# Differential attention in one layer: nine projection units of a head go between the head's own first steps, and its two prompt groups to its end

## The chip, the cores and the metric

The kernel runs as one program on 8 cores of one Trainium2 chip. Each core has its own data and there is no exchange between them. The metric is the device time of the slowest core in microseconds (us), as a median over executions. Engines: PE is TensorE, ACT is ScalarE, DVE is VectorE, POOL is GpSimd, SP is SyncE.

## What is computed

One layer of a mixer. A layer norm with a shift and a scale gives h; then two branches run on h, a differential attention over 8 heads and a retention over 8 heads; both are gated, merged, projected and normed again. The change touches the first branch and the preparation of h:

```python
h = (_layernorm(x, MOD_EPS) * (1.0 + scale) + shift)
qa, ka, va, za, qr, kr, vr, zr = split(h @ p['w_in'])
# prompt tokens: attention over their own 256 tokens, no rotation
# latent tokens: qa, ka rotated by position; keys = 256 cached + 2048 latent
s = einsum('bqhmd,bkhmd->bmhqk', q, k) * scale      # m = 0, 1
p = softmax(s, axis=-1)
w = p[:, 0] - lam * p[:, 1]
oa = einsum('bhqk,bkhd->bqhd', w, v)
oa = oa * rsqrt(mean(square(oa)) + eps) * subln_g * (1.0 - lam_init)
oa = (oa * silu(za)) @ w_pa
```

Each core takes two prompts of 256 tokens, 1024 latent tokens of its own (queries and keys) and the 1024 other latent tokens of the same request (keys and values alone): 2560 tokens, 20 tiles of 128.

## The kernel before

Four stages follow each other on every engine: start, attention, retention, output. The order inside each is written down in tables, and the engines meet only through semaphores.

**Start.** Tokens come in as 20 tiles `XT` (8 buffers), handled as ten pairs `p`. For one pair PE transposes 2 x 8 blocks (`turn(p, k)`, L528 to L539), ACT writes six of the eight blocks of `hT` and DVE two, each with scale and shift; DVE takes statistics of the two tiles four places ahead, POOL makes their root (`root`), ACT norms them in place (`norm`, L502). Behind the pairs 2 to 9 stand the projection units of head 0 (`units_behind`, `FIRST_UNITS`). SP issues the load of a tile when the tile that held its buffer has been transposed; the tables `ropeC`, `ropeS` and, on POOL's queue, four blocks of `w_mod` and the weights `WA` of head 0 go the same way.

**A unit** is one projection of 512 tokens for one head: 8 matmuls of 128x512 (or 32 of 128x128 for `v`) into PSUM bank 6 or 7, in 8 parts. q, k, v, z with number 0 are the prompt's 512 tokens; `kr`, `qr`, `v`, `z` 1 to 4 are latent tokens (3 and 4: the other 1024, keys and values alone). A head has 16 units. DVE reads each out of PSUM (`unit_read`); for `kr` and `qr` it makes two operations, and POOL two more (`rope`, L1066) before `kT` or `qT` is there; a `z` first needs a tanh on ACT (`silu_tanh`).

**Attention.** A head has 6 groups of 256 queries: groups 0 and 1 are the two prompts (one step each), 2 to 5 are latent queries (nine steps each: cached keys, then eight times 256 latent keys). In a step PE makes 4 score matmuls (`scores`, two steps ahead), ACT one exponential of 128x1024 (L879), PE 8 product matmuls (L827). At the end of a group DVE combines the two softmaxes (`fin`, L1013 to L1024; PE's next `products` waits on `o_rd` for its first five operations), POOL makes a root, DVE scales (`on`), PE transposes (`tr`, L837) and DVE writes `oagT` (L1055). `plan_attention` (L635) spreads parts of units over the 38 steps of a head, twice as many at a group's last step, and turns of `tr` between them. In head h these are the 16 units of head h+1; in head 7 they are four small ones (`gate_part`, L782). So head 0's units all stand in the start, and head 7 has none beside it.

## Time and profile before

| what | us |
|---|---|
| median of 3 runs (1160.53 to 1161.56) | 1160.53 |
| the profiled execution | 1160.23 |
| its span, slowest core (core 2) | 1159.2 |
| shortest span of a core (core 1) | 1147.4 |
| PE busy | 976.3 |
| ACT busy | 575.4 |
| DVE busy | 550.1 |
| POOL busy | 386.8 |

The trace has for every instruction an engine, a line of the kernel, a start and a duration, and for idle time what ended it. On PE the duration of one matmul overlaps the next; what counts is the distance from one start to the next. PEld are weight loads that run beside the matmuls.

### The profile page before, as it was taken

What the parts mean: (1) busy time and instruction counts of PE and PEld (TensorE: products, weight loads), DVE (VectorE), ACT (ScalarE), POOL (GpSimd) and SP (SyncE); (2) the same over time, 40 slices, a digit from 0 to 9 for tenths busy, and PEclk for the clock granted to TensorE, in tenths of its full rate; (3) what the DMA queues carried; (4) which work ended last, traced back from release to release, by engine and by line L of the source; (5) the groups of instructions that cost most, each with busy time, mean ns of one, the idle gap of its engine ahead of it and who ended that gap; (6) DMA issues with size and microseconds to landing.
All of it is one profiled execution on the core that took longest, in us unless ns stands there. A gap on an engine that the chain in (4) does not pass through costs nothing.

```text
span 1159.2 us, 26358 instructions; the slowest of 8 cores (1147.4 to 1159.2 us)
## 1 busy us (share of the span) xinstructions
PE 976.3 (84%) x9189; PEld 625.3 (54%) x9296; DVE 550.1 (47%) x1481; ACT 575.4 (50%) x838; POOL 386.8 (33%) x552
## 2 busy tenths in 40 slices
...
GB/s 175 220 253 61 110 20 19 21 20 38 19 38 20 15 25 20 38 21 38 19 20 74 2 23 34 35 34 32 36 13 6 155 120 143 109 73 123 177 155 145
DMA packets 58032, 78.24 MB, mean 67 GB/s; under 512 B 5552, under 2 KB 48304, under 8 KB 57648
## 3 DMA queue, kind: packets, MB, share of 16 engines
...
q14 instruction: 49, 0.40, 0.1%
...
## 4 chain that ended last, share of the span: by engine, by line
PE 65%; issue 10%; DVE 9%; DMA 7%; ACT 5%; POOL 4%; DVEq 0%; SPq 0%; ACTq 0%; POOLq 0%
PE PS L1498 14%; PE PS L827 11%; PE PS L768 9%; PE PS L1191 9%; PE PS L806 6%; PE PS L765 5%; DMA s_WG<-wg 3%; DMA s_wm<-w_mod 3%; PE PS L1483 3%; PE PS L1196 2%; ACT s_E L879 2%; DMA s_XT<-xs 2%; DVE s_oa L1020 1%; ACT s_onr L1303 1%; PE PS L837 1%
## 5 line engine op out<-in xcount | busy, mean ns | idle before, releaser
L879 ACT ACTIVATE s_E<-PS 128x1024 bf16<-128x1024 f32 x304 | 308.8, 1024 | 177.6 <-PE PS L806 175.1
L827 PE MATMUL PS<-s_vS,s_E 128*128 128x129 bf16 x2176 | 168.6, 220 | 13.2 <-ACT s_E L879 7.1
L827 PEld LDWEIGHTS PS<-s_vS,s_E 128*128 128x128 bf16 x2176 | 140.9, 98 | 61.0 <-issue 25.9
L768 PE MATMUL PS<-s_hTa,s_WA 128*128 128x512 bf16 x529 | 146.6, 384 | 14.0 <-DVE s_tza L982 5.0
L1100 POOL TENSOR_TENSOR s_ss<-s_ss,s_eps 128x2 f32<-128x2 f32 x48 | 9.5, 198 | 319.7 <-DVE s_o L1024 319.7
L1498 PE MATMUL PS<-s_hTa,s_WG 128*128 128x512 bf16 x375 | 91.2, 395 | 20.5 <-DMA s_WG<-wg 19.7
L806 PE MATMUL PS<-s_qT,s_kT 64*128 64x256 bf16 x1088 | 106.8, 275 | 0.0
L1191 PE MATMUL PS<-s_WR,s_hTa 128*128 128x256 bf16 x768 | 89.9, 273 | 0.0
L768 PEld LDWEIGHTS PS<-s_hTa,s_WA 128*128 128x128 bf16 x576 | 44.9, 98 | 69.3 <-issue 42.1
L1191 PEld LDWEIGHTS PS<-s_WR,s_hTa 128*128 128x128 bf16 x768 | 73.8, 98 | 7.8
L1072 POOL TENSOR_TENSOR s_rs<-s_rs,s_ropeS 128x512 f32<-128x512 f32 x48 | 61.0, 1270 | 49.0 <-DVE s_rs L990 48.8
L1498 PEld LDWEIGHTS PS<-s_hTa,s_WG 128*128 128x128 bf16 x384 | 38.7, 101 | 69.7 <-issue 28.2
L1520 ACT ACTIVATE s_ta<-PS,s_bgTh 128x512 f32<-128x512 f32 x24 | 16.5, 687 | 107.2 <-PE PS L1498 107.2
L1559 DVE SCALAR_TENSOR_TENSOR s_ta<-s_ta,PS 128x512 f32<-128x512 f32 x24 | 16.5, 688 | 108.8 <-PE PS L1498 108.3
L1616 POOL TENSOR_TENSOR s_mT<-s_ta,s_tr 128x512 bf16<-128x512 f32 x24 | 30.2, 1260 | 90.6 <-DVE s_tr L1563 90.5
L765 PE MATMUL PS<-s_WA,s_hTa 128*128 128x128 bf16 x768 | 53.0, 220 | 3.5 <-DVE s_r L991 3.5
L539 PE MATMUL PS<-s_ident,s_XT 128*128 128x128 f32 x160 | 26.3, 331 | 32.7 <-ACT s_XT L502 31.0
L765 PEld LDWEIGHTS PS<-s_WA,s_hTa 128*128 128x128 bf16 x768 | 43.7, 98 | 15.0 <-issue 14.2
L1278 ACT ACTIVATE s_vr<-PS 128x256 bf16<-128x256 f32 x80 | 30.6, 382 | 41.1 <-DVE s_kd L1337 41.1
L1191 PE MATMUL PS<-s_WR,s_hTb 128*128 128x192 bf16 x512 | 48.1, 253 | 1.2 <-DVEq L375 1.2
L1055 DVE SCALAR_TENSOR_TENSOR s_oagT<-PS,s_gsc,s_tza 128x256 bf16<-128x256 f32 x48 | 23.1, 482 | 51.3 <-PE PS L837 51.3
L1514 ACT ACTIVATE s_Z<-s_Z,s_nbb,s_rsb 128x1024 f32<-128x1024 f32 x12 | 14.9, 1241 | 64.1 <-POOL s_nbb L1596 64.1
...
## 6 DMA issues: line engine op xcount, KB each, us to landing
...
```

Of the source, the lines that this page charges most:

```text
L539: ins = pe.transpose(t.PS[:, pair_bank(p, k), c0:c0 + 128], t.XT[g % NX][:, kt * 128:(kt + 1) * 128], t.ident)
L765: ins = pe.matmul(PS[:, b, t4 * 128:(t4 + 1) * 128], lhsT=hcols(t, kt, tt * 128, 128), rhs=W[:, kt, c0:c0 + 128], start=(kt == 0), stop=(k ...
L768: ins = pe.matmul(PS[:, b, :], lhsT=W[:, x, c0:c0 + 128], rhs=hcols(t, x, a * 512, 512), start=(x == 0), stop=(x == 7))
L806: ins = pe.matmul(PS[:, (gs % 2) * 2 + m, j * 256:(j + 1) * 256], lhsT=kap[64 * m:64 * m + 64, :], rhs=t.qT[i][64 * m:64 * m + 64, q0:q0 + ...
L827: ins = pe.matmul(PS[:, 4 + qt, m * 256:m * 256 + 129], lhsT=E[:, m, j, qt * 128:(qt + 1) * 128], rhs=vap, start=(kp == 0 and j == 0 and m ...
L879: act.activation(out=t.E[gs % 3], in_=PS[:, b:b + 2, :].rearrange("p m (j q) -> p m j q", j=2), func=AF.Exp, scale=0.125).then_inc(s.ex, 1)
L1072: pool.tensor_tensor(out=t.rs[ri % 2], in0=t.rs[ri % 2], in1=t.ropeS[:, (a - 1) * 512:a * 512], op=ALU.mult).then_inc(s.rope_m, 1)
L1191: ins = pe.matmul(PS[:, b, t2 * 256:t2 * 256 + 256 - c0], lhsT=hcols(t, kt, tt * 128, 128), rhs=t.WR[i][:, kt, c0:256], start=(kt == 0), s ...
L1278: act.activation(out=t.vr[i][:, a * 2:a * 2 + 2, :], in_=pv[:, :, v0:v0 + 128], func=AF.Copy).then_inc(s.b_act, 1)
L1483: ins = pe.matmul(PS[:, tile_bank(tt) + hf, :], lhsT=t.mT[:, kt, tt * 128:(tt + 1) * 128], rhs=W[:, kt, hf * 512:(hf + 1) * 512], start=(k ...
L1498: ins = pe.matmul(PS[:, u % NB4, :], lhsT=W[:, kt, q * 128:(q + 1) * 128], rhs=src[:, kt, tg * 512:(tg + 1) * 512], start=(kt == 0), stop= ...
L1616: pool.tensor_tensor(out=t.mT[:, j, tg * 512:(tg + 1) * 512], in0=t.ta[n % 2], in1=t.tr[n % 2], op=ALU.add).then_inc(s.g_m, 1)
```

## The change

The units of a head are split in two lists. `EARLY_UNITS` (seven: what the first latent group needs for its first seven steps) are made during the head before, or in the start for head 0. `LATE_UNITS` (nine) are made during the head itself, in front of the early units of the next. The groups of a head run 2, 3, 4, 5, 0, 1 in place of 0 to 5. Head 7 now has its own nine late units and the four gate units. Waits follow: the scores with key step 7 of the first group wait for `kr` 4, those of group 4 for `qr` 2, the prompt groups for q, k, v 0. The weights of head h+2 are issued at the fourth group of head h and no longer at its first step; the gate weights go to `WA[0]` and to `wm[3]`; the retention's first weights are issued at the third group of head 7. In front of the attention PE waits for all of `hT`.

```diff
-HEAD_UNITS = (("kr", 1), ("qr", 1), ("kr", 2), ("kr", 3), ("kr", 4), ("qr", 2), ("q", 0), ("k", 0), ("v", 0),
-              ("z", 0), ("v", 1), ("v", 2), ("v", 3), ("v", 4), ("z", 1), ("z", 2))
-FIRST_UNITS = ((("q", 0), ("k", 0), ("v", 0), ("z", 0)), (("kr", 1), ("qr", 1), ("v", 1), ("z", 1)),
-               (("kr", 2), ("qr", 2), ("v", 2), ("z", 2)), (("kr", 3), ("v", 3)), (("kr", 4), ("v", 4)))
-GROUP_STEPS = (1, 1, 9, 9, 9, 9)
+EARLY_UNITS = (("kr", 1), ("qr", 1), ("kr", 2), ("kr", 3), ("v", 1), ("v", 2), ("v", 3))
+LATE_UNITS = (("kr", 4), ("v", 4), ("z", 1), ("qr", 2), ("z", 2), ("q", 0), ("k", 0), ("v", 0), ("z", 0))
+FIRST_UNITS = ((), (("kr", 1), ("qr", 1), ("v", 1)), (("kr", 2), ("v", 2)), (("kr", 3), ("v", 3)), ())
+Z_ORDER = (1, 2, 0)
+GROUPS = (2, 3, 4, 5, 0, 1)
+GROUP_STEPS = (9, 9, 9, 9, 1, 1)
...
-        todo = parts if h < 7 else gates
+        units = [(h, kind, a) for kind, a in LATE_UNITS] + ([(h + 1, kind, a) for kind, a in EARLY_UNITS] if h < 7 else gates)
+        todo = [unit + (x,) for unit in units for x in range(PARTS)]
...
+    pe.wait_ge(s.hT_a, len(ACT_BLOCKS) * 10)
+    pe.wait_ge(s.hT_d, len(DVE_BLOCKS) * 10)
...
         if g == 2 and kp == 0:
-            pe.wait_ge(s.rope_add, 6 * (h + 1))
+            pe.wait_ge(s.rope_add, 6 * h + 4)
             if h == 0:
                 pe.wait_ge(s.ck_ld, 16)
+        if g == 2 and kp == 7:
+            pe.wait_ge(s.rope_add, rope_count(h, "kr", 4))
+        if g == 4 and kp == 0:
+            pe.wait_ge(s.rope_add, rope_count(h, "qr", 2))
...
         if g == 2 and kp == 1:
+            pe.wait_ge(s.u_dve, U2[h, "v", 3] + 1)
+        if g == 2 and kp == 7:
             pe.wait_ge(s.u_dve, U2[h, "v", 4] + 1)
...
-        if g == 0:
-            pool.wait_ge(s.u_pe, U2[(h,) + HEAD_UNITS[-1]] + 1 if h else U2[(0,) + FIRST_UNITS[-1][-1]] + 1)
+        if pos == 3 and kp == 0:
+            pool.wait_ge(s.u_pe, U2[(h,) + LATE_UNITS[-1]] + 1)
             if h < 6:
                 load_wa(nc, d, t, s, h + 2)
-            else:
-                load_gate(nc, d, t, s, h - 6)
-            if h == 7:
-                load_wr(nc, d, t, s, 0)
-                load_wr(nc, d, t, s, 1)
+            if h == 6:
+                load_gate(nc, d, t, s, 0)
+                load_gate(nc, d, t, s, 1)
+        if h == 7 and pos == 2 and kp == 0:
+            load_wr(nc, d, t, s, 0)
+            load_wr(nc, d, t, s, 1)
```

PE's program at the seam between start and attention, before (`WA0` holds the weights of head 0, `WA1` those of head 1; x32 with `WA` first is a `v` unit; L806 are scores, L827 products):

```order
L765 MATMUL PS<-s_WA0_59_101,s_hTb_2_44 128x128 x32
L768 MATMUL PS<-s_hTb_2_44,s_WA0_59_101 128x512 x8
L765 MATMUL PS<-s_WA0_59_101,s_hTb_2_44 128x128 x32
L806 MATMUL PS<-s_qT0_60_102,s_kT0_62_104 128x256 x8
L827 MATMUL PS<-s_vS0_64_106,s_E0_80_122 128x129 x8
L806 MATMUL PS<-s_qT0_60_102,s_ckT_50_92 128x256 x4
L768 MATMUL PS<-s_hTa_1_43,s_WA1_52_94 128x512 x6
L827 MATMUL PS<-s_vS0_64_106,s_E1_81_123 128x129 x8
```

And in the changed program, where the same lines are L774, L777, L820 and L844:

```order
L774 MATMUL PS<-s_WA0_59_101,s_hTb_2_44 128x128 x32
L820 MATMUL PS<-s_qT0_60_102,s_ckT_50_92 128x256 x4
L820 MATMUL PS<-s_qT0_60_102,s_kT0_62_104 128x256 x4
L844 MATMUL PS<-s_cvb_51_93,s_E0_80_122 128x129 x8
L820 MATMUL PS<-s_qT0_60_102,s_kT0_62_104 128x256 x4
L777 MATMUL PS<-s_hTb_2_44,s_WA0_59_101 128x512 x3
L844 MATMUL PS<-s_vS0_64_106,s_E1_81_123 128x129 x8
L820 MATMUL PS<-s_qT0_60_102,s_kT0_62_104 128x256 x4
L777 MATMUL PS<-s_hTb_2_44,s_WA0_59_101 128x512 x3
```

The units with `WA0` that stood ahead of the first scores stand behind the first products now, and the first step is one on cached keys (`ckT`, `cvb`).

PE's program where head 7 begins (qT1, kT1 and vS1 are head 7's), before:

```order
L827 MATMUL PS<-s_vS1_65_107,s_E2_82_124 128x129 x8
L806 MATMUL PS<-s_qT1_61_103,s_ckT_50_92 128x256 x4
L782 MATMUL PS<-s_WA0_59_101,s_silB_43_85 128x512 x2
L827 MATMUL PS<-s_vS1_65_107,s_E0_80_122 128x129 x8
L806 MATMUL PS<-s_qT1_61_103,s_kT1_63_105 128x256 x4
L782 MATMUL PS<-s_WA0_59_101,s_silB_43_85 128x512
L827 MATMUL PS<-s_cvb_51_93,s_E1_81_123 128x129 x8
L806 MATMUL PS<-s_qT1_61_103,s_kT1_63_105 128x256 x4
L782 MATMUL PS<-s_WA0_59_101,s_silB_43_85 128x512
```

And in the changed program (L777 with `hTb` and `WA1` is the `kr` 4 unit of head 7, L854 a turn):

```order
L820 MATMUL PS<-s_qT1_61_103,s_kT1_63_105 128x256 x4
L774 MATMUL PS<-s_WA1_52_94,s_hTb_2_44 128x128 x20
L844 MATMUL PS<-s_cvb_51_93,s_E2_82_124 128x129 x8
L820 MATMUL PS<-s_qT1_61_103,s_kT1_63_105 128x256 x4
L777 MATMUL PS<-s_hTb_2_44,s_WA1_52_94 128x512 x3
L844 MATMUL PS<-s_vS1_65_107,s_E0_80_122 128x129 x8
L820 MATMUL PS<-s_qT1_61_103,s_kT1_63_105 128x256 x4
L777 MATMUL PS<-s_hTb_2_44,s_WA1_52_94 128x512
L854 MATMUL PS<-s_identb_7_49,s_on0_89_131 128x128 x2
```

Where one or two gate matmuls stood between two steps, two or three parts of head 7's own units stand.

DVE's program at the seam of heads 0 and 1, before (L982 reads a z, L990 and L991 a `kr`, L1049 is `on`, L1055 the write of `oagT`):

```order
L982 SCALAR_TENSOR_TENSOR s_tza_56_98<-s_tmpz_71_113,PS 128x512
L1013 RECIPROCAL s_rr_75_117<-PS 128x4
L1016 TENSOR_SCALAR s_o_1_84_126<-PS,s_rr_75_117,s_neglam_66 128x128 x2
L1020 SCALAR_TENSOR_TENSOR s_oa_87_129<-PS,s_rr_75_117,s_o_1_84_126 128x128 x2
L1024 SCALAR_TENSOR_TENSOR s_o_1_84_126,s_ss_78_120<-s_oa_87_129 128x128 x2
L1049 TENSOR_SCALAR s_on_91_133<-s_oa_88_130,s_ss_79_121 128x128 x2
L990 STREAM_SHUFFLE s_rs_68_110<-PS 128x512
L991 TENSOR_TENSOR s_r_0_66_108<-PS,s_ropeC_99 128x512
L1049 TENSOR_SCALAR s_on_89_131<-s_oa_86_128,s_ss_77_119 128x128 x2
L1055 SCALAR_TENSOR_TENSOR s_oagT_45<-PS,s_gsc_67,s_tza_55_97 128x256
L1049 TENSOR_SCALAR s_on_90_132<-s_oa_87_129,s_ss_78_120 128x128 x2
L990 STREAM_SHUFFLE s_rs_69_111<-PS 128x512
```

And in the changed program (L995 reads a `v`, L1007 and L1008 a `kr`, L1030 to L1041 are `fin`, L1066 `on`, L1072 the write of `oagT`):

```order
L995 CAST s_vS_65_107<-PS 128x4x128
L1030 RECIPROCAL s_rr_76_118<-PS 128x4
L1033 TENSOR_SCALAR s_o_2_85_127<-PS,s_rr_76_118,s_neglam_66 128x128 x2
L1037 SCALAR_TENSOR_TENSOR s_oa_88_130<-PS,s_rr_76_118,s_o_2_85_127 128x128 x2
L1041 SCALAR_TENSOR_TENSOR s_o_2_85_127,s_ss_79_121<-s_oa_88_130 128x128 x2
L1066 TENSOR_SCALAR s_on_89_131<-s_oa_86_128,s_ss_77_119 128x128 x2
L995 CAST s_vS_65_107<-PS 128x4x128
L1066 TENSOR_SCALAR s_on_90_132<-s_oa_87_129,s_ss_78_120 128x128 x2
L1066 TENSOR_SCALAR s_on_91_133<-s_oa_88_130,s_ss_79_121 128x128 x2
L1072 SCALAR_TENSOR_TENSOR s_oagT_45<-PS,s_gsc_67,s_tza_55_97 128x256
L1007 STREAM_SHUFFLE s_rs_68_110<-PS 128x512
L1008 TENSOR_TENSOR s_r_0_66_108<-PS,s_ropeC_99 128x512
```

Between the ends of the short groups DVE now reads `v` units, and the first `kr` of a head's steps comes after three `on` and a write.

## Rows read from the trace of the kernel before

**Rows 1.** Page: totals; the dearest group (busy, mean ns, idle before).

```profile
PE 976.3 (84%) x9189; PEld 625.3 (54%) x9296; DVE 550.1 (47%) x1481; ACT 575.4 (50%) x838; POOL 386.8 (33%) x552
...
L879 ACT ACTIVATE s_E<-PS 128x1024 bf16<-128x1024 f32 x304 | 308.8, 1024 | 177.6 <-PE PS L806 175.1
```

**Rows 2.** Windows by stage: busy of each engine, then clock, DMA share, GB/s.

```profile
57.30:122.87 65.57, 47.64 (x371) 34.66 (x376) 40.89 (x86) 43.01 (x72) 29.67 (x68) 0.95 0.68 156
122.87:602.12 479.25, 440.67 (x4964) 276.09 (x5020) 248.10 (x736) 292.16 (x326) 151.60 (x175) 1.00 0.14 27
602.12:653.06 50.94, 41.16 (x471) 25.33 (x480) 16.59 (x67) 37.92 (x38) 8.07 (x15) 0.97 0.40 53
653.06:661.12 8.06, 1.54 (x15) 0.95 (x17) 4.38 (x15) 0.00 (x0) 1.18 (x3) 0.86 0.00 1
```

**Rows 3.** Timeline of PE in the start: start us, us; idle before.

```profile
57.29 3.65 PE L539 MATMUL PS<-s_ident,s_XT 128*128 128x128 f32 x16 [5.64 <-ACT s_XT L502]
65.60 4.80 PE L768 MATMUL PS<-s_hTa,s_WA 128*128 128x512 bf16 x15 [4.66 <-ACT s_hTa L512]
70.24 1.91 PE L539 MATMUL PS<-s_ident,s_XT 128*128 128x128 f32 x16
...
124.54 0.61 PE L827 MATMUL PS<-s_vS,s_E 128*128 128x129 bf16 x8 [1.05 <-ACT s_E L879]
```

**Rows 4.** Timeline of ACT in the start.

```profile
63.47 2.83 ACT L512 ACTIVATE s_hTa<-PS,s_shiftT,s_scale1T 128x256 bf16<-128x256 f32 x6
66.16 2.38 ACT L502 ACTIVATE s_XT<-s_XT,s_nbl,s_rsl 128x1024 f32<-128x1024 f32 x2
```

**Rows 5.** Timelines of DVE (first two) and POOL (last two), start.

```profile
73.18 1.27 DVE L578 BATCH_NORM_STATS2 s_st<-s_XT 128x6 f32<-128x512 f32 x2
...
80.68 0.99 DVE L608 TENSOR_SCALAR s_hTa<-PS,s_scale1T,s_shiftT 128x256 bf16<-128x256 f32 x2
...
75.04 0.19 POOL L456 TENSOR_TENSOR s_rsl<-s_mv,s_epsm 128x1 f32<-128x1 f32 x1 [8.09 <-DVE s_mv L582]
...
76.40 0.19 POOL L462 TENSOR_TENSOR s_nbl<-s_zero,s_nbl 128x1 f32<-128x1 f32 x1
```

**Rows 6.** Token tile 12, issued at 61.0 us: from issue to landing.

```profile
DMA to landing us min/median/max: 13.8/13.8/13.8
```

**Rows 7.** Window in the start, columns as in group 2.

```profile
66.00:68.00 2.00, 2.00 (x6) 0.73 (x5) 0.00 (x0) 2.00 (x3) 0.66 (x3) 0.50 1.06 280
```

**Rows 8.** Chain that ended last: one place of heads 5 and 6.

```profile
487.24 1.24 PE PS L768 x5
...
554.59 1.24 PE PS L768 x5
```

**Rows 9.** What PE waited for in head 4: us, times, longest.

```profile
PE PS L827 <- DVE s_oa L1020: 1.7, 3, 0.9
PE PS L837 <- DVE s_r L991: 1.1, 1, 1.1
```

**Rows 10.** Timeline in head 5: PE steps, then a rotary read on DVE, POOL.

```profile
474.47 0.27 PE L837 MATMUL PS<-s_identb,s_on 128*128 128x128 bf16 x2 [1.11 <-DVE s_r L991]
...
475.23 0.62 PE L827 MATMUL PS<-s_vS,s_E 128*128 128x129 bf16 x8
...
476.10 0.82 PE L768 MATMUL PS<-s_hTa,s_WA 128*128 128x512 bf16 x3
...
476.76 0.62 PE L827 MATMUL PS<-s_vS,s_E 128*128 128x129 bf16 x8
...
479.45 0.82 PE L768 MATMUL PS<-s_hTa,s_WA 128*128 128x512 bf16 x3
...
480.48 0.73 DVE L990 STREAM_SHUFFLE s_rs<-PS 128x512 f32<-128x512 f32 x1
...
482.77 1.26 POOL L1078 TENSOR_TENSOR s_kT<-s_r,s_rs 128x512 bf16<-128x512 f32 x1
```

**Rows 11.** Timeline of PE at the end of head 7.

```profile
658.46 0.27 PE L837 MATMUL PS<-s_identb,s_on 128*128 128x128 bf16 x2 [4.45 <-DVE s_oagT L1055]
```

More of the change, by code:

```diff
@@ L478, in pool_start, with gate_place @@
                 rope(nc, t, s, 0, kind, a)
+def gate_place(t, hf):
+    return (t.WA[0], t.wm[3])[hf]
 def load_gate(nc, d, t, s, hf):
     wv = d.wmod.rearrange("(kt p) c -> p kt c", p=128)
-    nc.gpsimd.dma_start(out=t.WA[hf], in_=wv[:, :, 2048 + hf * 512:2048 + (hf + 1) * 512]).then_inc((s.wa_ld0, s.wa_ld1)[hf], 16)
+    nc.gpsimd.dma_start(out=gate_place(t, hf), in_=wv[:, :, 2048 + hf * 512:2048 + (hf + 1) * 512]).then_inc((s.wa_ld0, s.wm_ld3)[hf], 16)
 MEMSETS = 10
@@ L660, in plan_attention @@
     later, turns = [], []
-    parts = [(kind, a, x) for kind, a in HEAD_UNITS for x in range(PARTS)]
-    gates = [("g", n, x) for n in range(4) for x in range(PARTS)]
+    gates = [(8, "g", n) for n in range(4)]
     weight = sum(g - 1 + LAST_WEIGHT for g in GROUP_STEPS)
@@ L690, in plan_attention @@
                 while emitted < len(todo) and emitted * weight < done * len(todo):
-                    kind, a, x = todo[emitted]
-                    key = ("g", a) if kind == "g" else (h + 1, kind, a)
+                    uh, kind, a, x = todo[emitted]
+                    key = ("g", a) if kind == "g" else (uh, kind, a)
                     if x == 0:
@@ L700, in plan_attention @@
                         if kind == "z":
-                            later.append((gs + 1, ("zz", h + 1, a)))
+                            later.append((gs + 1, ("zz", uh, a)))
                     emitted += 1
@@ L717, in rope_count @@
 def rope_count(h, kind, a):
-    units = HEAD_UNITS if h else [u for group in FIRST_UNITS for u in group]
-    order = [u for u in units if u[0] in ("qr", "kr")]
+    units = (EARLY_UNITS if h else [u for group in FIRST_UNITS for u in group])
+    order = [u for u in tuple(units) + LATE_UNITS if u[0] in ("qr", "kr")]
     return 6 * h + order.index((kind, a)) + 1
@@ L726, in p2_steps @@
     for h in range(8):
-        for g in range(6):
-            for kp in range(GROUP_STEPS[g]):
-                yield h, g, kp, gs
+        for pos in range(6):
+            for kp in range(GROUP_STEPS[pos]):
+                yield h, pos, kp, gs
                 gs += 1
```

38 lines of the change are left out of this document (20 added, 18 removed).

## The prediction

> **What bounds the kernel now.** I read the page's totals and groups first. PE is busy 84% of the span, ACT 50%; the dearest single group is ACT's exponential, 304 times 1.024 us [rows 1]. That is an average over stages with different limits, so I cut the span at the places the change touches [rows 2]. From 122.87 to 602.12 us, heads 0 to 6, PE is busy 440.7 of 479.3 us: PE is the bound. In head 7 (602.12 to 653.06) PE is busy 41.2 of 50.9 us and ACT 37.9: it has no units of its own, and its steps run at ACT's pace. From 57.3 to 122.87, the start, PE is busy 47.6 of 65.6 us and ACT 43.0, DVE 40.9: nobody is full, the engines wait for each other in turn. So before, 28 us of unit work sit in the stage where nothing is full, and head 7 has PE time to spare. The change carries nine of sixteen units from the one to the other, since each head hands the same number on.
>
> Then the chain and the steps. The same place comes back after 554.59 - 487.24 = 67.35 us [rows 8]: the period of a steady head. A step of it begins 476.76 - 475.23 = 1.53 us after the one before, and three parts of a unit take 476.76 - 476.10 = 0.66 us of it, 0.22 each [rows 10]. A unit of 8 parts is so 1.73 us (0.216 each), a step without parts 0.88 us of PE, less than ACT's 1.02.
>
> **Term 1, the start.** Taken out: 9 units, 15.6 us of PE, and their reads on DVE, three tanh on ACT, two rotations (four operations of 1.27 us) on POOL. The end is not found by subtracting that; I walked the pairs with the durations of the rows, each engine in its order.
> Durations: a turn of PE 1.91 us [rows 3]; six ACT evictions 2.83, two norms 2.38 [rows 4]; DVE's two evictions 0.99 and then about 1.6 per tile of statistics; POOL's root 1.5 per tile, from 75.04 to 76.59 [rows 5].
> Until pair 2 nothing changes. Now PE stands 4.66 us and begins the first unit at 65.60, and pair 3 is turned at 70.24 [rows 3]. That wait names ACT, which had long been done; it is for the weights. With no unit there pair 3 can be turned when ACT has normed its tiles, 63.5 (its evictions start there [rows 4]), ready at 66.4. Pair 4: its norms end at 68.5 [rows 4], turned by 71.5. Token tile 12, issued at 61.0 as before, lands 13.8 us later, 74.8 [rows 6]; DVE takes it and tile 13 until about 78, then reads `kr` 1 and `qr` 1 until 81. POOL's four rotary operations end at about 85.5, its roots for pair 7 at 89, ACT's norms at 90.3, turn 7 at 93. The last two pairs then go at ACT's pace, 2.83 + 2.38 = 5.2 us each: turn 9 is done at 103.2, its evictions at 106.4. The change makes PE wait for them before the scores (before, it did not), and the first products follow 1.7 us later as now (124.54 - 122.87 [rows 3]): 108.1. At full clock, that is.
> Clock: after that 4.66 us stand PE ran at 0.50 of its clock, 1.2 GHz [rows 7], and the unit took 4.80 us for 15 matmuls in place of about 3.4 [rows 3]; a turn took 3.65 in place of 1.91. The thinned start stands still at least once for as long, ahead of turn 7. I add 1.4: first products at 109.5 in place of 124.54, **-15.0 us**. Bounds: -18 (pair 9 at ACT's pace throughout) and -9 (four turns and a unit more at half clock, and tiles 14 to 17 as slow to land as tile 12).
> The Trainium skill, TensorE: Matmul & The Clock Gate, "HAM oscillation — how this bites in real kernels", says that PE idle between bursts keeps falling back to half clock. It speaks against this change, as the start gets thinner; the row agrees that it happens. Were all 27 us of PE work left in the start at half clock, only the turns and units that others wait for would count, which is the -9 above.
>
> **Term 2, head 0.** From 124.54 to head 7's first products at 602.12 there are 477.6 us; six heads of 67.35 leave 73.5 for head 0. Its excess comes from small decay operations on DVE that stand ahead of reads PE waits for. In the new order they stand at steps where DVE has no group end behind it, but for two; I take **-2.5** (bounds 0 and -5).
>
> **Term 3, heads 1 to 6.** Same 38 steps, same 16 units, so only stalls differ. In a head now PE waits 1.7 us for the ends of groups (`fin`) in three places and 1.1 us for DVE's read of `kr` 1, which is queued behind two `fin` and an `on` [rows 9], [rows 10]. After, `v` reads (one operation of 0.7, not two) stand there, and the turn that waited stands in `kr` 4, behind a wait on `v` 3: the 1.1 goes. New are two waits on the path. Scores of key step 7 are issued after the products of step 5 and need `kr` 4 rotated; from its last part to there are one more part, two steps, a turn and the products: 0.22 + 2 x 1.53 + 0.22 + 0.55 = 4.05 us. The chain for such a read takes 3.8 us: a unit's matmuls end at 479.45 + 0.82 = 480.27, its shuffle stands at 480.48, POOL's last operation ends at 482.77 + 1.26 = 484.03 [rows 10]. So it fits with 0.3 to spare; if DVE is late by its `on` operations, the excess is paid. Likewise `v` 3 must be read when the second step's products come: two steps against `fin`, `on` and the read, about even. `kr` 1 now is read just ahead of the third group's `fin`. I take -1.1 + 0.6 = -0.5 per head, **-3.0** (bounds -7 and +5, the latter 0.8 us of stall per head at the head's beginning).
> The loads of weights move from the seam to the fourth group; each occupies POOL about 1 us and lands a head early, so their cost is nothing. Gate and retention weights are as much ahead.
>
> **Term 4, head 7.** It had 50.94 us [rows 2]. Now it has 13 units of the 16 of a steady head: 67.35 - 3 x 1.73 = 62.2. With 13 units its PE work per step (0.88 + 2.7 x 0.216 = 1.46) is above ACT's 1.02, so PE bounds it. **+11.2** (bounds +10.5, the PE sum 38 x 0.88 + 13 x 1.73 + 1.5 of turns + 4.2 of stalls = 61.6, and +13).
>
> **Term 5, behind head 7.** The last `fin`, root, `on` and three turns take 8.06 us [rows 2], with PE waiting 4.45 of it [rows 11]. Now three groups end in the last three steps, so two more `on` (0.5 each) queue there: **+0.8** (0 to +2). Retention and output are untouched, 0: their program is the same, and its first weights are there.
>
> **Sum**, against the profiled execution's 1160.2 us: -15.0 - 2.5 - 3.0 + 11.2 + 0.8 = -8.5, so 1151.7. The median of the runs shown is 1160.5, 0.3 above it, which gives **1152**. A difference under 0.2% (2.3 us) can't be told from none here.
>
> **Rivals.**
> A. *The nine units simply change place*: the start shrinks by only what head 7 grows. It needs first products at 115 or later. For it: half clock, and the DMA share of 1.06 where the later tiles are loaded [rows 7]. Against it: ACT's 43.0 us [rows 2] less three tanh would end before 100 us. With a start of -9 and head 0 at -1: -9 - 1 - 3 + 11.2 + 0.8 = -1.0, 1159.2. Chance 0.11.
> B. *The head's first steps wait for their own units*, slower. DVE reaches `kr` 4 late, behind `on`, a write and PE's turn; POOL adds its 2.5 us; scores of step 7 hold PE, and `v` 3 holds step 1. This is paid in eight heads. Against -15 - 2.5 + 11.2 + 0.8 = -5.5 it decides from 0.7 us per head, and shows slower from 1.0 us; at 1.5 us it gives +6.5: 1167. For it: the slack is 0.3 us by my count. Against it: DVE is busy half the time, and such a read starts 0.2 us after the unit in the trace. Chance 0.09.
> C. *More than I take*: the start keeps full clock (-17), and the stalls at the seam go without new ones (-1.1 per head): -17 - 4 - 6.6 + 10.7 + 0.6 = -16.3: 1144. Chance 0.15.
> The forecast, between these, has 0.65; its own range is 1147 to 1157.5.
>
> **Range and chances.** 1144 to 1160 reaches to rival C's value and takes in most of A; it leaves out B and the far end of C. Faster by over 0.2%: forecast 0.65 + C 0.15 = 0.80 (1158.2 is the limit, which A misses); same 0.11; slower 0.09.
>
> **What would show it.** Right: first products at 107 to 112 us; steady heads at 66.3 to 67.3 between equal places; head 7 from 61 to 63.5 us; no wait of PE on POOL's `rope` over 0.3 us per head; 8.5 to 9.5 us from the last products to the retention's first matmul. Wrong: PE's scores named as waiting for POOL `s_kT` or products for DVE `s_vS` in each head (B); turns at 3.6 us in pairs 5 to 9, or first products beyond 114 (A); steady heads under 66.3 (C).

## The result, and the profile after

The changed kernel took 1143.73 us (median; 1143.17 the lowest) against 1160.53, a ratio of 0.9856 (0.984 to 0.9873): 16.8 us faster, where 8.5 were forecast and the range ended at 1144. Its profiled execution took 1143.43 us, span 1142.4 on core 7. (One execution in which a die ran at a lower clock is left out, as are such executions of the kernels below.)

The page's totals and three groups, as in [rows 1]:

```profile
PE 985.6 (86%) x9296; PEld 627.5 (55%) x9296; DVE 549.8 (48%) x1481; ACT 574.4 (50%) x838; POOL 387.7 (34%) x552
...
L896 ACT ACTIVATE s_E<-PS 128x1024 bf16<-128x1024 f32 x304 | 308.5, 1024 | 163.8 <-PE PS L820 163.8
L844 PE MATMUL PS<-s_vS,s_E 128*128 128x129 bf16 x2176 | 168.1, 220 | 6.8 <-ACT s_E L896 2.3
...
L820 PE MATMUL PS<-s_qT,s_kT 64*128 64x256 bf16 x1088 | 106.6, 274 | 1.9 <-POOL s_kT L1095 1.2
```

In the whole span these scores waited only 1.2 us for POOL's rotated keys by name: rival B did not come. The windows by stage, cut at the same events as [rows 2] (first turn of pair 2, first scores, head 7's first products, the last products, retention):

```profile
61.33:111.92 50.59, 34.56 (x257) 27.83 (x258) 33.64 (x72) 41.23 (x69) 26.31 (x65) 0.84 0.80 186
111.92:577.74 465.82, 446.81 (x5014) 277.58 (x5015) 244.21 (x727) 292.87 (x327) 151.76 (x174) 1.00 0.17 29
577.74:640.93 63.19, 56.30 (x600) 32.96 (x601) 25.51 (x82) 38.01 (x39) 11.46 (x16) 1.00 0.28 41
640.93:649.03 8.10, 2.40 (x19) 1.18 (x20) 5.86 (x22) 0.00 (x0) 2.14 (x5) 0.90 0.00 1
```

Head 7 is PE's now (56.3 of 63.2 us), as the heads before it (446.8 of 465.8). The start, timeline of PE on core 7:

```profile
61.33 3.64 PE L543 MATMUL PS<-s_ident,s_XT 128*128 128x128 f32 x16 [7.24 <-ACT s_XT L506]
66.89 3.65 PE L543 MATMUL PS<-s_ident,s_XT 128*128 128x128 f32 x16 [1.93 <-ACT s_XT L506]
...
85.80 3.57 PE L774 MATMUL PS<-s_WA,s_hTa 128*128 128x128 bf16 x32 [5.07 <-DVE s_r L1008]
...
105.98 1.50 PE L543 MATMUL PS<-s_ident,s_XT 128*128 128x128 f32 x12 [0.27 <-ACT s_XT L506]
...
113.58 0.61 PE L844 MATMUL PS<-s_cvb,s_E 128*128 128x129 bf16 x8 [1.05 <-ACT s_E L896]
```

The first two turns shown take 3.65 us, at a granted clock of 0.50 (1.2 GHz), and PE stands 5.07, as expected, yet the last pair is turned at 106. On this core pair 2 came at 61.33, on the core of [rows 3] at 57.29, before anything changed: data arrive by a few us differently on each core. So I compare stages as means over the eight cores of one execution, from first products to first products. "From pair 2" is the time from the start of its turn to the first products, "head 7" the time from its first to the last products; e1 to e15 are the experiments below.

| kernel | first products | from pair 2 | head 0 | 1 | 2 | 3 to 6, each | head 7 |
|---|---|---|---|---|---|---|---|
| before | 124.3 | 66.1 | 72.1 | 69.4 | 68.1 | 67.4 | 50.4 |
| changed | 111.3 | 52.0 | 68.6 | 66.0 | 66.2 | 65.9 | 62.2 |
| e1 `v` units in the seam | 124.2 | 66.3 | 70.8 | 68.0 | 66.9 | 66.6 | 50.8 |
| e2 order of groups alone | 126.4 | 68.3 | 73.4 | 66.4 | 66.3 | 66.4 | 50.0 |
| e3 start's PE work doubled | 108.0 | 50.3 | 68.2 | 66.0 | 66.2 | 65.9 | 60.9 |
| e4 head 7 thin | 108.6 | 50.6 | 69.3 | 66.0 | 66.2 | 66.0 | 56.1 |
| e5 three units in the start | 106.6 | 49.4 | 67.1 | 66.0 | 66.2 | 65.9 | 60.8 |
| e6 retention loads later | 107.5 | 49.6 | 69.1 | 66.0 | 66.2 | 65.9 | 60.8 |
| e7 `v` ahead of the third end | 108.4 | 50.5 | 70.5 | 68.1 | 67.2 | 67.0 | 60.8 |
| e8 `kr` 3 in the seam | 109.0 | 51.0 | 71.5 | 69.5 | 67.7 | 67.4 | 61.8 |
| e9 before, decays moved | 123.6 | 66.3 | 71.9 | 68.1 | 68.1 | 67.4 | 50.0 |
| e10 changed, decays moved | 108.8 | 50.5 | 68.3 | 66.0 | 66.2 | 65.9 | 61.9 |
| e11 = e5 + e6 | 107.1 | 49.5 | 67.2 | 66.0 | 66.2 | 65.9 | 60.8 |
| e12 = e11, `kr` 1 moved | 107.2 | 49.3 | 66.9 | 65.4 | 65.5 | 65.3 | 60.8 |
| e13 before, thin rotation | 124.6 | 66.7 | 71.5 | 68.7 | 68.1 | 67.3 | 51.0 |
| e14 changed, thin rotation | 108.2 | 50.7 | 69.6 | 66.0 | 65.7 | 65.4 | 60.9 |
| e15 e8, thin rotation | 109.2 | 50.7 | 69.9 | 68.0 | 66.2 | 66.1 | 59.9 |

By these means: start -13.0, head 0 -3.5, heads 1 to 6 -11.0 (3.4 + 1.9 + four times about 1.5), head 7 +11.8, behind it 0.0, retention and output -0.8: -16.5. In both kernels heads 3 to 6 agree within 0.1 us between cores, and between kernels that leave them as they are. From pair 2, the kernels that share the changed kernel's start (e3, e4, e6 to e8, e10, e14, e15) took 49.6 to 51.0 us, so its own 52.0 is at the upper end; its single cores took 49.3 to 55.3. Head 0 of the changed kernel has two lengths, 68.2 to 68.4 us on six cores and 69.7 on two.

What the start lost is to be seen in PE's waits for DVE's reads of units, before (core 2, 57.3 to 122.87 us):

```profile
PE PS L768 <- DVE s_tza L982: 5.0, 2, 3.7
PE PS L765 <- DVE s_r L991: 3.5, 2, 1.8
PE PS L768 <- DVE s_vS L978: 2.2, 4, 1.1
```

and after (core 7, 61.3 to 111.9 us):

```profile
PE PS L774 <- DVE s_r L1008: 5.1, 1, 5.1
```

From the end of the last turn to the first products it is 5.2 us on each core, where before, with units behind the last pair, it was 7.9 to 8.5: that is 3 of the 14 us that the way from pair 2 lost. The other 11 were lost between the pairs.

A steady head by the chain that ended last ([rows 8] of before), 459.82 - 393.99 = 65.83 us, and its waits, as in [rows 9]:

```profile
393.99 1.40 PE PS L777 x6
...
459.82 1.40 PE PS L777 x6
```

```profile
PE PS L844 <- DVE s_oa L1037: 1.9, 4, 0.7
```

The 1.1 us for `s_r` are gone, and no named wait came in their place. The 1.9 is the head of 314.1 to 380.2 us; as a mean of heads 3 to 6 over all cores, PE waited 1.20 us for `fin` (1.67 before), none for `s_r` (1.11 before) and none for the exponential (0.32 before). All idle time of PE in such a head, the waits too short to be named included, fell from 3.8 to 2.4 us. Where the groups of head 3 end (PE; then DVE; then POOL):

```profile
360.05 0.61 PE L844 MATMUL PS<-s_cvb,s_E 128*128 128x129 bf16 x8 [0.67 <-DVE s_oa L1037]
...
377.68 0.61 PE L844 MATMUL PS<-s_vS,s_E 128*128 128x129 bf16 x8 [0.52 <-DVE s_oa L1037]
...
380.19 0.61 PE L844 MATMUL PS<-s_cvb,s_E 128*128 128x129 bf16 x8 [0.35 <-DVE s_oa L1037]
```

```profile
357.05 0.73 DVE L1007 STREAM_SHUFFLE s_rs<-PS 128x512 f32<-128x512 f32 x1
...
359.71 1.04 DVE L1041 SCALAR_TENSOR_TENSOR s_o<-s_oa 128x128 f32<-128x128 f32 x1
```

```profile
359.34 1.26 POOL L1095 TENSOR_TENSOR s_kT<-s_r,s_rs 128x512 bf16<-128x512 f32 x1
```

At the third end (360.05) `kr` 1's read stands ahead of `fin`, and PE waits longest. In the seam (377.68, 380.19) only `v` reads do. An operation of `fin` that takes 0.28 us elsewhere took 1.04, until POOL's rotation had ended; this is taken up with e13 to e15.

### The profile page after: what moved, and what is told of

Same layout as the page of the kernel before. It is cut to its first block, busy times and chain, and to the rows that moved or that the text cites. A ratio compares the mean times of both kernels' runs of the same rounds, so it can differ in the third digit from the quotient of the medians.

```text
span 1142.4 us, 26473 instructions; the slowest of 8 cores (1129.9 to 1142.4 us)
## 1 busy us (share of the span) xinstructions
PE 985.6 (86%) x9296; PEld 627.5 (55%) x9296; DVE 549.8 (48%) x1481; ACT 574.4 (50%) x838; POOL 387.7 (34%) x552
## 4 chain that ended last, share of the span: by engine, by line
PE 67%; DMA 9%; issue 8%; DVE 8%; ACT 4%; POOL 3%; DVEq 0%; SPq 0%; ACTq 0%; POOLq 0%
PE PS L1516 14%; PE PS L777 12%; PE PS L844 11%; PE PS L1209 9%; PE PS L820 7%; PE PS L774 4%; DMA s_XT<-xs 3%; DMA s_wm<-w_mod 3%; PE PS L1501 3%; DMA s_WG<-wg 3%; PE PS L1214 2%; DVE s_oa L1037 1%; ACT s_onr L1321 1%; ACT s_hTb L516 1%; DVE s_kd L1355 1%
## 5 line engine op out<-in xcount | busy, mean ns | idle before, releaser
L844 PE MATMUL PS<-s_vS,s_E 128*128 128x129 bf16 x2176 | 168.1, 220 | 6.8 <-ACT s_E L896 2.3
L844 PEld LDWEIGHTS PS<-s_vS,s_E 128*128 128x128 bf16 x2176 | 141.1, 97 | 58.7 <-issue 19.9
L777 PE MATMUL PS<-s_hTa,s_WA 128*128 128x512 bf16 x576 | 158.5, 382 | 0.5 <-ACT s_hTa L516 0.5
L820 PE MATMUL PS<-s_qT,s_kT 64*128 64x256 bf16 x1088 | 106.6, 274 | 1.9 <-POOL s_kT L1095 1.2
L777 PEld LDWEIGHTS PS<-s_hTa,s_WA 128*128 128x128 bf16 x576 | 42.7, 97 | 59.5 <-issue 36.5
L1516 PEld LDWEIGHTS PS<-s_hTa,s_WG 128*128 128x128 bf16 x384 | 38.2, 100 | 65.3 <-issue 22.3
L1538 ACT ACTIVATE s_ta<-PS,s_bgTh 128x512 f32<-128x512 f32 x24 | 16.5, 688 | 103.4 <-PE PS L1516 103.4
L1577 DVE SCALAR_TENSOR_TENSOR s_ta<-s_ta,PS 128x512 f32<-128x512 f32 x24 | 16.5, 687 | 104.0 <-PE PS L1516 103.4
L774 PE MATMUL PS<-s_WA,s_hTa 128*128 128x128 bf16 x768 | 55.1, 223 | 5.1 <-DVE s_r L1008 5.1
L774 PEld LDWEIGHTS PS<-s_WA,s_hTa 128*128 128x128 bf16 x768 | 45.9, 100 | 18.2 <-issue 14.8
L1072 DVE SCALAR_TENSOR_TENSOR s_oagT<-PS,s_gsc,s_tza 128x256 bf16<-128x256 f32 x48 | 23.2, 484 | 53.4 <-PE PS L854 53.3
L543 PEld LDWEIGHTS PS<-s_ident,s_XT 128*128 128x128 f32 x160 | 24.0, 179 | 45.1 <-issue 45.0
```

Source lines behind the costliest of these rows:

```text
L543: ins = pe.transpose(t.PS[:, pair_bank(p, k), c0:c0 + 128], t.XT[g % NX][:, kt * 128:(kt + 1) * 128], t.ident)
L774: ins = pe.matmul(PS[:, b, t4 * 128:(t4 + 1) * 128], lhsT=hcols(t, kt, tt * 128, 128), rhs=W[:, kt, c0:c0 + 128], start=(kt == 0), stop=(k ...
L777: ins = pe.matmul(PS[:, b, :], lhsT=W[:, x, c0:c0 + 128], rhs=hcols(t, x, a * 512, 512), start=(x == 0), stop=(x == 7))
L820: ins = pe.matmul(PS[:, (gs % 2) * 2 + m, j * 256:(j + 1) * 256], lhsT=kap[64 * m:64 * m + 64, :], rhs=t.qT[i][64 * m:64 * m + 64, q0:q0 + ...
L844: ins = pe.matmul(PS[:, 4 + qt, m * 256:m * 256 + 129], lhsT=E[:, m, j, qt * 128:(qt + 1) * 128], rhs=vap, start=(kp == 0 and j == 0 and m ...
L1516: ins = pe.matmul(PS[:, u % NB4, :], lhsT=W[:, kt, q * 128:(q + 1) * 128], rhs=src[:, kt, tg * 512:(tg + 1) * 512], start=(kt == 0), stop= ...
```

## The experiments

**e1, the seam's units alone** (on the kernel before).

```diff
-HEAD_UNITS = (("kr", 1), ("qr", 1), ("kr", 2), ...
+HEAD_UNITS = (("v", 1), ("v", 2), ("kr", 1), ("qr", 1), ("kr", 2), ...
```

> The kernel before, with one change: in each head's list of units two v units stand first, so that what DVE reads between the ends of the short groups at the seam of two heads is one operation of a v unit and no longer the two operations of kr 1. Group order, start and head 7 stay as before. Theory 1 (the steady heads of the changed kernel are 66.0 and not 67.35 us because the kr 1 read no longer stands in the seam): the period falls by 1.1 to 1.4 us in seven heads, 1151 to 1153 us in all. Theory 2 (it comes from the order of the groups): the period stays 67.3, 1160 us.

Ratio 0.9945 (0.9923 to 0.9967); a steady head 66.6 us, 0.8 less, between the two theories.

**e2, the order of groups alone** (all sixteen units a head early; the loads of weights again at a head's first step).

```diff
+EARLY_UNITS = (the sixteen, kr 1 first); LATE_UNITS = ()
-FIRST_UNITS = ((), (("kr", 1), ("qr", 1), ("v", 1)), ...
+FIRST_UNITS = ((("q", 0), ("k", 0), ("v", 0), ("z", 0)), ... as before
-            pe.wait_ge(s.rope_add, 6 * h + 4)
+            pe.wait_ge(s.rope_add, 6 * (h + 1))
```

> The changed kernel with the order of groups alone (2, 3, 4, 5, 0, 1): all 16 units of a head are again made in the head before, the start has all 16 of head 0, head 7 only the four gate units (with one more place for a turn in each, as the ends of three groups come together there). Theory 1: no gain in the heads, period 67.0 to 67.4, first products near 124, head 7 near 51 to 53 us, total 1158 to 1163. Theory 2 (the order makes the heads shorter): period 66.0, total 1150 to 1152.

Ratio 0.9956 (0.994 to 0.9972); a steady head 66.4 us, 1.0 less, and head 1 66.4 in place of 69.4. Each alone ends the 1.1 us wait for `s_r` (in its place stand 0.5 for `s_on` in e1 and, in one head, 0.7 for `s_tza` in e2). The changed kernel, which has both, gives 1.5. What e1 and e2 gain in a steady head needs no unit to leave the start.

**e3, e4, the start and head 7.** e3 makes each unit of the start twice. e4 leaves out seven of eight matmuls of head 7's nine own units (its output is not the reference's).

```diff
-            for x in range(PARTS):
-                unit_part(nc, t, s, 0, kind, a, x)
+            for again in range(2):
+                for x in range(PARTS):
+                    unit_part(nc, t, s, 0, kind, a, x, again == 1)
```

```diff
+            thin = h == 7 and (kind, a) in LATE_UNITS
+            if thin and kt < 7:
+                continue
```

> The changed kernel, with the matmuls of the seven units in the start made twice: 12 us more PE work there, the same reads. Theory 1 (the start is paced by the loop over ACT's norms, DVE's statistics and reads and POOL's roots and rotations, PE stands half of it): first products move by 4 us at most, 1144 to 1148 us. Theory 2 (the start got shorter by the PE work that left it): first products 10 to 12 us later, 1154 to 1156 us.

> The changed kernel, with one of eight matmuls left of each of head 7's nine late units (their outputs are so not the projections; waits, reads and everything else stay): 13.6 us less PE work in head 7. Theory 1 (PE bounds head 7 now, the units there are what was given back): head 7 falls from 61 to 63 to about 51 to 52 us, total 1132 to 1135 us. Theory 2 (head 7 is long through its waits for kr 4, v 3 and the ends of groups): 4 us less at most, 1140 us or more.

e3: 0.983 (0.9813 to 0.9848), from pair 2 50.3 us, as the others, with PE busy 44.6 us of it on core 7, where the changed kernel had 35.2: PE's work in the start bounds nothing. Of the clock e3 tells little, as its granted clock was 1.00 from about 80 us on. e4: 0.98 (0.9778 to 0.9822). Head 7 took 56.1 us, between the two theories: 6.1 less than the changed kernel's mean, 4.7 less than the 60.8 of its undisturbed cores (see e6), for 13.6 us less of PE work, since then it waits for its own units (what PE waited for on core 0, where head 7 was longest, 58.0):

```profile
PE PS L850 <- DVE s_oa L1043: 4.3, 5, 1.6
PE PS L850 <- ACT s_E L902: 2.1, 6, 0.8
PE PS L850 <- DVE s_vS L1001: 1.5, 2, 1.1
PE PS L826 <- POOL s_kT L1101: 1.1, 1, 1.1
```

Rival B's waits are real, then, and are hidden where PE is full.

**e5, three units back in the start; e6, retention loads later.**

```diff
-... (("kr", 2), ("v", 2)), (("kr", 3), ("v", 3)), ())
+... (("kr", 2), ("q", 0), ("v", 2), ("k", 0)), (("kr", 3), ("v", 0), ("v", 3)), ())
```

```diff
-        if h == 7 and pos == 2 and kp == 0:
+        if h == 7 and pos == 3 and kp == 0:
```

> The changed kernel with three of head 0's late units (q 0, k 0, v 0) made in the start again, behind pairs 6, 7 and 8, and so 13 units beside head 0. Theory 1 (in the start PE stands for the loop over ACT, DVE and POOL, so PE work there is free and only the reads cost): first products 0 to 2 us later, head 0 shorter by 3 to 5 us, 2 to 4 us less than the changed kernel in all. Theory 2 (units in the start cost their PE time): 5 us later there, nothing gained.

> The changed kernel with the load of the retention's first two weight tiles issued nine steps later in head 7. In the changed kernel PE stood 1.2 to 2.8 us in head 7 on four of eight cores, for nothing that the profile names, just while these loads were running. Theory 1 (the load is in the way of PE's own instruction fetch at that place): no such stand in head 7 on any core, or at another place only; the slowest core 1 to 2 us faster. Theory 2 (unconnected): the stand stays at the same step.

e5: 0.9809 (0.9793 to 0.9825); the first products came no later. Head 0 fell by 1.5 us and not by the 3 to 5 expected for 5.2 us of PE work; what took up the rest is open. So three units with plain reads cost the start nothing; which of the other six (two rotary ones, three with a tanh, one value unit) it was that the start got shorter by, no run separates. Of e6 two executions count, 1137.05 and 1141.33 us, too few for a ratio; its profile shows head 7 at 60.8 us on all cores. The changed kernel's 62.2 holds a stand that no wait explains, ahead of the four score matmuls of one step, here on core 7 with the share of DMA around it:

```profile
620.89 0.39 PE L820 MATMUL PS<-s_qT,s_ckT 64*128 64x256 bf16 x4 [2.29 <-issue]
```

```profile
617.00:621.00 4.00, 1.72 (x28) 1.31 (x26) 1.29 (x2) 1.47 (x2) 0.00 (x0) 1.00 1.09 150
```

That e6 has no such stand does not show that the loads make it: e3, e5, e7, e8 and e15 kept them where they were and had no such stand on any core either. The same place in e3, on core 7, with as much DMA and PE busy throughout:

```profile
608.50:612.50 4.00, 4.00 (x64) 3.16 (x64) 0.84 (x3) 2.86 (x4) 0.00 (x0) 1.00 1.13 136
```

The cause stays open.

**e7, e8, rotary reads elsewhere.** e7 puts `v` 1 first among the early units, so that no rotary read precedes the third end; that pushes `kr` 3 towards the seam. e8 puts it in the seam on purpose. Both wait for it at key step 5. The first added line is e7's, the second e8's.

```diff
-EARLY_UNITS = (("kr", 1), ("qr", 1), ("kr", 2), ("kr", 3), ("v", 1), ("v", 2), ("v", 3))
+EARLY_UNITS = (("v", 1), ("kr", 1), ("qr", 1), ("kr", 2), ("kr", 3), ("v", 2), ("v", 3))
+EARLY_UNITS = (("kr", 1), ("qr", 1), ("kr", 2), ("v", 1), ("v", 2), ("kr", 3), ("v", 3))
```

> The changed kernel with v 1 first among the early units, so that DVE reads a v unit (one operation) ahead of the end of the third group and reads kr 1 (two operations) behind it; kr 3 moves to just ahead of the short groups, and the wait for it to the scores of key step 5. Theory 1 (what a steady head still loses is DVE reads of two operations that are queued ahead of a group's end): the 0.7 us wait there goes, the period falls by 0.4 to 0.7 us, 3 to 5 us in all. Theory 2 (nothing hangs on what is read there any more): within 1 us.

> The changed kernel with kr 3 read between the ends of the short groups at the seam, where v 2 was, and the v units earlier; the wait for kr 3 stands at the scores of key step 5. It puts the two operations of a kr read back into the seam. Theory 1 (a kr read in the seam is what cost the steady heads before): the period rises by 0.5 to 1.1 us in seven heads, 4 to 8 us more in all. Theory 2 (the gain per head is from the order of groups): no change over 1 us.

e8: 0.9943 (0.9924 to 0.9961), a steady head back at 67.4. e7, against my expectation, 0.9913 (0.9893 to 0.9933), heads of 67.0. Its seam behind head 4 (PE, DVE, POOL of core 4):

```profile
444.71 0.83 PE L846 MATMUL PS<-s_vS,s_E 128*128 128x129 bf16 x8 [0.71 <-DVE s_oa L1039]
...
448.24 0.44 PE L846 MATMUL PS<-s_cvb,s_E 128*128 128x129 bf16 x5 [1.14 <-DVE s_oa L1039]
```

```profile
441.71 0.73 DVE L1009 STREAM_SHUFFLE s_rs<-PS 128x512 f32<-128x512 f32 x1
442.34 0.67 DVE L1010 TENSOR_TENSOR s_r<-PS,s_ropeC 128x512 f32<-128x512 f32 x1
...
444.58 1.34 DVE L1043 SCALAR_TENSOR_TENSOR s_o<-s_oa 128x128 f32<-128x128 f32 x1
```

```profile
444.37 1.41 POOL L1097 TENSOR_TENSOR s_kT<-s_r,s_rs 128x512 bf16<-128x512 f32 x1
```

`kr` 3's read stands between two `fin` of the seam, the rotation behind it holds the next: PE waits 0.71 and 1.14, where the changed kernel has, behind the same head (core 7),

```profile
443.52 0.61 PE L844 MATMUL PS<-s_vS,s_E 128*128 128x129 bf16 x8 [0.22 <-issue]
446.03 0.61 PE L844 MATMUL PS<-s_cvb,s_E 128*128 128x129 bf16 x8 [0.35 <-DVE s_oa L1037]
```

The third end did get shorter (0.32 for 0.66 in this head; 0.4 in the mean of heads 3 to 6), the seam longer by 1.5. My edit did two things, and the unwanted one was the larger.

**e9, e10, decays away from the seam** (before; changed).

```diff
-ACT_DECAY.update({44 + 2 * h: 10 + h for h in range(8)})
-DVE_DECAY = {8: 0, 12: 1, 35: 2, 37: 3, 39: 4}
+ACT_DECAY.update({56 + 2 * h: 10 + h for h in range(8)})
+DVE_DECAY = {8: 0, 12: 1, 50: 2, 52: 3, 54: 4}
```

> The kernel before with one thing moved: the three decay operations of DVE (multiply, multiply and add over 128x8x128) stand at steps 50, 52 and 54, in the middle of a group of head 1, and not at steps 35, 37 and 39, around the seam between heads 0 and 1; the last sixteen decay exponentials of ACT stand from step 56 and not from step 44. Open is why heads 0, 1 and 2 of the kernel before took 72.1, 69.4 and 68.1 us where heads 3 to 6 took 67.4, and the changed kernel's head 1 took 66.0. Theory 1, the decay work falls upon the seam, where DVE has two prompt groups to end and rotary reads besides: heads 0 to 2 lose together 2 to 4 us (head 0 to about 71, head 1 to 67.5 to 68, head 2 to 67.4 to 68), in all 1155 to 1157. Theory 2, the long heads are the settling of the order of groups after the start, whatever DVE does besides: within 1 us of the kernel before, 1158 to 1160.

> The changed kernel with the same move of the decay work (DVE's at steps 50, 52 and 54, ACT's last sixteen from step 56). Its head 0 took 68.6 us and its head 1 66.0, against 65.8 to 66.2 later. Theory 1, what is left of the long head 0 is the decay work of steps 35 and 37 beside the seam: head 0 falls by 0.5 to 1.5 us and head 1 rises by up to 0.5, in all 1142 to 1144. Theory 2, it comes from the first steps of head 0 alone, with ACT's decays of steps 4 to 32 between the exponentials: no change, 1143 to 1145.

e9: 0.9983 (0.9972 to 0.9995); only head 1 is shorter, by up to 1.3 us (cores of the kernel before stand at 68.7 or 70.1, so 0.6 of it at the least). In head 0 of the kernel before the move is worth 0.3 us (71.3 and 71.0 on the cores of the shorter length). e10: 0.9824 (0.9807 to 0.9841), the rest of the heads the same, head 0 -0.3 in the mean. But six of e10's cores had the longer length of head 0, 68.7, where the changed kernel has 69.7, and two the shorter, 67.1 to 67.2 for 68.2: like with like, the decays cost the changed kernel's head 0 about 1.0 us. They explain that and a part of head 1's excess before; the rest of heads 0 to 2 they do not.

**e11, e12, the best version.** e11 is e5 with e6. e12 also exchanges `kr` 1 of the next head with `z` 0 of this one.

```diff
+        if h < 7:
+            n = units.index((h, "z", 0))
+            units[n:n + 2] = [units[n + 1], units[n]]
```

> The changed kernel with two of the tried edits together: three units of head 0 in the start (first products at 106.6 us) and the two retention loads behind the third group of head 7 and not behind the second (no stand of PE in head 7). If the two add, it ends 0 to 2 us below the version with three units in the start alone: 1133.5 to 1136. If the stand of PE in head 7 is gone already when less work lies in the heads, the same as that version, 1135 to 1136.

> The same, and in each head the first unit of the next head's keys (rotary) changes places with the last unit of this head's gates: the rotary read of 1.40 us of DVE then no longer ends just ahead of the third group's end, where the changed kernel waits 0.67 us for s_oa and the version with a value unit there 0.32. If a rotary read ahead of a group's end costs that, heads 0 to 6 lose 0.3 us each and it ends 2 us below the version without, 1131.5 to 1134. If the tanh and the gate's read of DVE take its place, or the next rotary read falls upon the end instead, nothing to 2 us more.

e11: 0.9815 (0.9797 to 0.9832), the same as e5: there no stand was left to remove. e12: 0.9765 (0.9746 to 0.9784), its executions 1130.0 to 1131.3 us, the fastest kernel of this study; a steady head 65.3, 0.6 less and not 0.3. Behind head 4 (PE, core 4; third end, then the seam):

```profile
414.83 0.61 PE L847 MATMUL PS<-s_cvb,s_E 128*128 128x129 bf16 x8 [0.32 <-DVE s_oa L1040]
...
432.18 0.62 PE L847 MATMUL PS<-s_vS,s_E 128*128 128x129 bf16 x8 [0.22 <-issue]
434.70 0.61 PE L847 MATMUL PS<-s_cvb,s_E 128*128 128x129 bf16 x8 [0.35 <-DVE s_oa L1040]
```

The seam is as it was in the changed kernel (0.22 and 0.35). Of the 0.6 us, 0.4 come from the third end, in the mean of heads 3 to 6, and 0.2 from a step shortly ahead of it (1.76 us to 1.53), where the tanh of `z` 0 had stood on ACT in front of an exponential.

**e13 to e15, what of a rotary read costs** (before; changed; e8). POOL's two operations per rotary unit work on 16 columns and not on 512 from head 2 on.

```diff
+    n = 512 if h < 2 else 16
-    pool.tensor_tensor(out=t.rs[ri % 2], in0=t.rs[ri % 2], ...
+    pool.tensor_tensor(out=t.rs[ri % 2][:, 0:n], in0=t.rs[ri % 2][:, 0:n], ...
```

> The kernel before, with POOL's two rotation operations of each rotary unit from head 2 on cut from 512 to 16 columns (the rest of the keys and queries of these heads is left as an earlier head wrote it, so the output isn't the reference's); DVE's reads, all waits and all of PE's work stay. Heads 3 to 6 take 67.4 us each with the full rotation. Theory D, a rotary read costs by DVE's own 1.40 us: 67.2 to 67.5 again, the wait of the turn for s_r stays at 1.1 us, in all 1157 to 1160. Theory P, POOL's rotation holds DVE's operations that read two tiles of SBUF (on 1.20 and 1.10 us in place of 0.48): these go to about 0.5 and heads 3 to 6 to 66.2 to 66.8, in all 1151 to 1156.

> The changed kernel with the same cut of POOL's rotations from head 2 on. Heads 3 to 6 took 65.9 us. There one operation of 0.28 us took 1.04 at the third group's end, and PE waited 0.67 us there. Theory D: 65.8 to 65.9. Theory P: the 1.04 goes to 0.28, but the 0.67 us end before that operation, so the gain is small: 65.5 to 65.8, and the difference between the kernel before and the changed one in a steady head shrinks from 1.5 to about 0.8 us when both are cut so. In all 1134 to 1138.

> The version with the third rotary key unit read in the seam (e8), with the same cut of POOL's rotations from head 2 on. Its heads 3 to 6 took 67.6, 67.3, 67.7 and 67.0 us, 1.5 above the changed kernel. Theory D: no change, 67.4 in the mean. Theory P: most of the 1.5 us goes, 66.0 to 66.5; between the two, both parts are real, and the difference from e14's heads is DVE's own.

e13: 1.0003 (0.9993 to 1.0013). In the kernel before, two operations of `on` that took 1.20 us for `kr` 1's rotation fell to 0.47 (below, DVE of before, then of e13), and nothing was won; the turn of e13, last, waits its 1.11 us all the same. It begins 0.25 us after the end of `kr` 1's read (471.53) in e13 as in the kernel before (474.22), so it is the read that it waits for, though here the profile names `s_on`:

```profile
474.14 1.20 DVE L1049 TENSOR_SCALAR s_on<-s_oa,s_ss 128x128 bf16<-128x128 f32 x2
```

```profile
471.45 0.47 DVE L1049 TENSOR_SCALAR s_on<-s_oa,s_ss 128x128 bf16<-128x128 f32 x2
```

```profile
471.78 0.27 PE L837 MATMUL PS<-s_identb,s_on 128*128 128x128 bf16 x2 [1.11 <-DVE s_on L1049]
```

e14: 0.9827 (0.9786 to 0.9869), a steady head 65.4, 0.5 less. e15: 0.9858 (0.9841 to 0.9876), 66.1, so 1.4 less (67.42 to 66.06). A rotary read in the seam costs 67.4 - 65.9 = 1.5 us with the rotation and 66.1 - 65.4 = 0.7 without: half is DVE's own read, half is what the rotation holds up. Neither theory alone stands. Step by step, in the mean of heads 3 to 6, both e14 and e15 lose 0.2 us where `kr` 4's keys are awaited, which is the rotation's own length and holds nothing up, and 0.3 us behind an `on` that had taken 1.20. e15 alone loses 0.9 us more, at the first step behind the seam: there, in e8, a value unit's read stood behind an operation of `fin` that the rotation had held for 1.35 us. That the held operation of `fin` ends with POOL's (359.71 + 1.04 = 360.75 against 359.34 + 1.26 = 360.60) fits the Trainium skill, SBUF — State Buffer, "Who interferes with whom": DVE operations with two inputs in SBUF contend with a GpSimd operation that reads SBUF, and the one that comes second blocks fully.

## Why the prediction was wrong

**What bounds it, right.** PE in the heads, nobody in the start, and head 7 with room; the windows after show the same, with head 7 turned PE's.

**Term 1, the start: -15.0, measured -13.0.** From pair 2 I walked 109.5 - 57.29 = 52.2 us; the changed kernel took 52.0. What was off is the comparison with a single core: from pair 2 the kernel before took 67.2 us on core 2 and 66.1 in the mean, and in the changed execution pair 2 came 1.0 us later in the mean. In part the 52.2 is luck: without the clock's 1.4 us the walk gives 50.8, and that is what the later kernels with this start took (49.6 to 51.0). So whether the 1.4 us were paid stays open, as e3, with PE's extra work, ran at full clock. Rival A's slow turns were there (2.8 us at a clock of 0.67 in the middle of the start), but not its late first products.

**Terms 2 and 3, heads 0 to 6: -5.5, measured -14.5. This is the failed step**, the size of the stalls. Term 3 alone: -3.0 against -11.0. I took off 1.1 us per head and gave 0.6 back for new waits; a steady head lost 1.5. The order of groups alone gives -1.0 (e2), `v` units in the seam alone -0.8 (e1): the waits for `fin` fell too, by 0.5 us a head, and the one for the exponential by 0.3, which I had put at nothing. Against them stand 0.5 us more of waits too short to have a name. Of the new waits that I had priced at 0.6, `kr` 4's is there but small. It has no name in the waits; these products and scores stand 0.74 us apart, where other steps have 0.55:

```profile
322.00 0.62 PE L844 MATMUL PS<-s_vS,s_E 128*128 128x129 bf16 x8
322.74 0.39 PE L820 MATMUL PS<-s_qT,s_kT 64*128 64x256 bf16 x4
```

That is 0.19 us, and with thin rotations (e14) it is gone, where I had counted 0.3 to spare. `v` 3's wait doesn't appear. The one stall I named right as new, `kr` 1's read ahead of the third end, is 0.67 us, where the kernel before already waited 0.9 at one of its ends [rows 9], so it was no loss against it (e12 shows that 0.4 of it could be had).

The larger part of the miss is heads 1 and 2, 4.3 of 8.0 us (they lost 5.3, forecast was 1.0). I carried one steady saving over to heads 1 and 2, which were 2.0 and 0.7 us longer than the others before and are not after. I took heads 1 to 6 at 67.35 each, from a chain in heads 5 and 6, and put the whole rest, 73.5 us, to head 0. On that core head 0 had 71.3; 2.1 of my 73.5 were heads 1 and 2. In head 1 PE had waited 3.6 us for `fin` where later heads have 1.7, in head 2 1.5 us for `s_r` where they have 1.1. Of head 1's excess the decays explain up to 1.3 us (e9). Term 2 came near by its number (-2.5, measured -3.5), but not by its cause: I gave the decay operations for head 0's excess, and moving those around the seam took 0.3 us off it (e9). What made head 2 0.7 us longer, and head 0 by 4 to 5, stays open; the order of groups alone (e2) removes it in heads 1 and 2 and not in head 0, which took 73.4.

**Term 4, head 7: +11.2, measured +11.8.** Without the unexplained stand it is 60.8 (+10.4), below my range of +10.5 to +13; with the stand single cores come to 61.5 to 65.7, so the 11.8 is near 11.2 by luck. On core 1, the longest, PE stood 2.83 us and then ran at a granted clock of 0.50 (1.2 GHz) for about 6 us. **Term 5: +0.8, measured 0.0**: 8.1 us as before. PE waits there in three pieces (2.1, 1.6 and 0.9 us) and no longer in two (4.5 and 0.9), so the added `on` did not lengthen the stage.

**Rivals.** It came out as rival C, which had a chance of 0.15. Its -1.1 per head was nearest, though heads 3 to 6 lost 1.5 and heads 1 and 2 more; its -17 for the start was too much. That its 1144 meets the measured 1143.7 is therefore luck in part: the two misses cancel. What would have told C from the forecast is the length of every head of the kernel before: that is the lesson. A did not happen, and B was seen only in e4.
